# Attention by pairs of heads: one reciprocal and one evacuation for a pair, and another order of TensorE's step

## What was changed

The weights are scaled, turned and evacuated by pairs. VectorE adds the costs of both heads of pair n, then takes one reciprocal for the four sums of pair n-1 and scales both its heads. ScalarE evacuates both banks of pair n-2 in one instruction of 768 columns, once both heads are turned, and then does the exponentials of pair n. TensorE's step n becomes: scores of pair n+2, products of pair n-1, turn both heads of pair n. Both heads' turns now wait for the evacuation of the pair before. In the last step one block of the output product (was two) lies ahead of the last turn, and two (was one) ahead of the last pair's products. The compressed branch's turn moves behind the turns of pair 1.

```diff
@@ TensorE
-                    pe.wait_ge(s["prT_ready"], cum(l, "prT_ready", j - 1))
+                    pe.wait_ge(s["prT_ready"], cum(l, "prT_ready", j // 2))
                 for c in range(0, 3 * P, P):
                     m = nc.tensor.transpose(ps[:, 2 + j % 2, c:c + P], pr[:, j % BUF_W, c:c + P], ident)
...
-                pe.wait_ge(s["prT_ready"], cum(l, "prT_ready", 2 * n + 2))
+                pe.wait_ge(s["prT_ready"], cum(l, "prT_ready", n + 1))
...
             for n in range(NHD // 2):
-                turn_weights(2 * n)
                 if n + 2 < NHD // 2:
                     scores(n + 2)
                 if n >= 1:
                     weigh(n - 1)
-                if n == 1:
-                    turn_compressed()
+                turn_weights(2 * n)
                 if n == LAST:
...
-                    out_product(0, 0, 0, 2)
+                    out_product(0, 0, 0, 1)
                 turn_weights(2 * n + 1)
-            out_product(0, 0, 2, 3)
+                if n == 1:
+                    turn_compressed()
+            out_product(0, 0, 1, 3)
             weigh(LAST)
@@ ScalarE
-            def evac_weights(j):
-                act.wait_ge(s["turnedP"], cum(l, "turnedP", j + 1))
-                if j >= 4:
-                    act.wait_ge(s["summed"], cum(l, "summed", j // 2 - 1))
-                A(prT[:, j % 4, :], ps[:, 2 + j % 2, 0:3 * P], ACT.Copy).then_inc(s["prT_ready"], 1)
+            def evac_weights(n):
+
+                act.wait_ge(s["turnedP"], cum(l, "turnedP", 2 * n + 2))
+                if n >= 2:
+                    act.wait_ge(s["summed"], cum(l, "summed", n - 1))
+                b = 2 * (n % 2)
+                A(prT[:, b:b + 2, :], ps[:, 2:4, 0:3 * P], ACT.Copy).then_inc(s["prT_ready"], 1)
...
-            for step in range(NHD + LAG):
-                if step >= LAG:
-                    evac_weights(step - LAG)
-                if step < NHD:
-                    weights(step)
+            for n in range(TURNS + LAG):
+                if n >= LAG:
+                    evac_weights(n - LAG)
+                if n < TURNS:
+                    weights(2 * n)
+                    weights(2 * n + 1)
@@ VectorE
-            def scale_weights(j):
+            def scale_weights(n):
+
+                j0 = 2 * n
+                dve.wait_ge(s["expd"], cum(l, "expd", 2 * (j0 + 2)))
+                c.add(V.reciprocal(wgt[:, j0:j0 + 2, :], den[:, j0:j0 + 2, :]))
+                c.wait()
+                scale_head(j0)
+                scale_head(j0 + 1)
...
-            for step in range(NHD + 1):
-                if step < NHD:
-                    add_cost(step)
-                if step >= 1:
-                    scale_weights(step - 1)
-                if step == 2:
+            for n in range(TURNS + 1):
+                if n < TURNS:
+                    add_cost(2 * n)
+                    add_cost(2 * n + 1)
+                if n >= 1:
+                    scale_weights(n - 1)
+                if n == 1:
                     compressed_weights()
-                if step == 3:
                     used(dve, l, P_VA)
                     V.tensor_copy(va[:, 1, :], ps[:, 1, :]).then_inc(s["va_dve"], 1)
```

More of the change, by code:

```diff
@@ L177 @@
     cexp_in=1, cexp=1, cprob=1, cturn=1, cturned=1, score=24, costed=48, expd=48, scaled=24, turnedP=24,
-    prT_ready=24, summed=12, oT_dve=2, oT_act=2, wo_out=2, cost_made=16, blk_zero=1, hid_turned=1,
+    prT_ready=12, summed=12, oT_dve=2, oT_act=2, wo_out=2, cost_made=16, blk_zero=1, hid_turned=1,
     hidT_ready=1, x_added=4, logitsT=1, bias_out=1, bias_ready=1, logitsT_ready=1, routed=1, rank_in=1, ranked=1, counted=1, gexp_in=1, gexp=1,
@@ L395, in build_trunk @@
         NHD = len(HEADS)
-        LAG = 4
+        LAG = 2
+        TURNS = NHD // 2
         def pair_tile(n):
@@ L1054, in evac_out @@
                   ).then_inc(s["oT_act"], 1)
-            for step in range(NHD + LAG):
-                if step >= LAG:
-                    evac_weights(step - LAG)
-                if step < NHD:
-                    weights(step)
-                if step == 0:
+            for n in range(TURNS + LAG):
[4 more added lines that the diff above has]
+                    weights(2 * n + 1)
+                if n == 0:
                     act.wait_ge(s["cexp_in"], cum(l, "cexp_in", 1))
                     A(cs[:], cs[:], ACT.Exp, scale=-1.0).then_inc(s["cexp"], 1)
-                if step == LAG + 3:
+                if n == LAG + 1:
                     act.wait_ge(s["cturn"], cum(l, "cturn", 1))
@@ L1067, in act_layer @@
                       ).then_inc(s["cturned"], 1)
-                if step == 2 * WHOLE[1] + LAG + 1:
+                if n == WHOLE[1] + LAG + 1:
                     evac_out(1)
@@ L1344, in add_cost, with scale_head @@
                                            low[:, j, t:t + 1]).then_inc(s["costed"], 1)
-            def scale_weights(j):
+            def scale_weights(n):
[5 more added lines that the diff above has]
+                scale_head(j0 + 1)
+            def scale_head(j):
                 kind, h = HEADS[j]
-                dve.wait_ge(s["expd"], cum(l, "expd", 2 * (j + 1)))
-                c.add(V.reciprocal(wgt[:, j, :], den[:, j, :]))
-                c.wait()
                 for t in range(TT):
@@ L1399, in dve_layer @@
             compressed_costs()
-            for step in range(NHD + 1):
-                if step < NHD:
-                    add_cost(step)
-                if step >= 1:
-                    scale_weights(step - 1)
-                if step == 2:
+            for n in range(TURNS + 1):
[5 more added lines that the diff above has]
+                if n == 1:
                     compressed_weights()
-                if step == 3:
                     used(dve, l, P_VA)
                     V.tensor_copy(va[:, 1, :], ps[:, 1, :]).then_inc(s["va_dve"], 1)
-                if step == 2 * WHOLE[0] + 4:
+                if n == WHOLE[0] + 2:
                     evac_out(0)
-                if step == 2 * WHOLE[2] + 4:
+                if n == WHOLE[2] + 2:
                     evac_out(2)
```

## The program it belongs to

```python
# branch "a": 8 heads, dilated patterns (a count of visits per key goes in as a log)
s = einsum('bhqd,bhqjd->bhqj', qb, kg) * scale - m * dist
num / den                                   # softmax over the visited keys
# branches "s" and "w": 8 query heads over 2 key/value heads
p = softmax(where(okk, q @ ks * scale - m * dist, NEG)); o_s = p @ vs
p = softmax(where(wok, q @ kw * scale - m * wdist, NEG)); o_w = p @ vw
# compressed branch, with its own keys and values
return g0 * o_cmp + g1 * o_s + g2 * o_w
...
o = concatenate([oa, ob]); return o @ w_out
```

## Where the time went without the edit

| what | value |
|---|---|
| time, median of 3 runs | 838.88 us (838.72 to 839.02) |
| the profiled execution: its own time, its span | 838.09 us, 836.2 us |
| busy share of the span: PE, DVE, ACT | 98%, 32%, 18% |
| mean granted clock of TensorE | 0.997 of full speed |
| TensorE's waits for ScalarE's L1049 ahead of L696, whole span | 1.4 us, 2 times |
| busy in the 5 us from 105 to 110 us: PE, DVE, ACT | 5.00, 4.89, 5.00 us |
| busy in the 5 us from 120 to 125 us: PE, DVE, ACT | 4.27, 4.85, 4.43 us |
| pairs of layer 0, from the first turn to the last product | 96.23 to 130.94 us in the chain of waits |
| products of pair 4 and of pair 9 begin | 109.92 us, 123.80 us |

### Its profile

One profiled execution on the slowest core, in us unless ns is written; L12 is line 12 of the kernel. 1 busy time (PEld: TensorE's weight loads), 2 busy tenths in 40 slices (PEclk: granted clock), 3 DMA queues, 4 the chain that ended last, 5 costly groups with the idle time before them and its releaser, 6 DMA issues.

```text
span 836.2 us, 10366 instructions
## 1 busy us (share of the span) xinstructions
PE 818.8 (98%) x4242; PEld 443.5 (53%) x4242; DVE 270.5 (32%) x864; ACT 149.8 (18%) x409; POOL 19.0 (2%) x26
## 2 busy tenths in 40 slices
PE   8999999899999999999999999998999999999996
PEld 8987664453444434434498866544444344434342
DVE  2411690322121323233250138514211122413234
ACT  3010591210001000101211018602000010000111
POOL 1000000000001010000000000000000000100000
PEclk9999999999999999999999999999999999999998
DMA  9995306769999999999545822193999999999901
GB/s 374 424 373 195 113 2 279 274 246 423 426 430 425 429 425 427 426 424 425 222 168 186 355 101 102 25 394 135 411 426 430 429 427 426 424 426 428 419 13 50
DMA packets 21649, 262.10 MB, mean 313 GB/s; under 512 B 3069, under 2 KB 3069, under 8 KB 6112
## 3 DMA queue, kind: packets, MB, share of 16 engines
q1 hardware_dynamic: 19296, 254.72, 73.7%
q10 hardware_dynamic: 1152, 5.24, 1.6%
q0 software_dynamic: 1152, 1.46, 0.5%
HBM read 259.95 MB, written 4.19 MB: 316 GB/s over the span
## 4 chain that ended last, share of the span: by engine, by line
PE 92%; DVE 2%; issue 2%; ACT 2%; DMA 1%; SPq 0%; POOLq 0%; POOL 0%; ACTq 0%
PE ps L852 26%; PE ps L891 13%; PE ps L499 11%; PE ps L806 7%; PE ps L717 7%; PE ps L945 5%; PE ps L506 4%; PE ps L815 4%; PE ps L525 3%; PE ps L670 2%; PE ps L696 1%; PE ps L783 1%; DMA ring<-w_in_dram 1%; PE ps L586 1%; PE ps L655 1%
## 5 line engine op out<-in xcount | busy, mean ns | idle before, releaser
L852 PE MATMUL ps<-ring,work 128*64 128x512 f32 x736 | 160.8, 593 | 0.0
L852 PEld LDWEIGHTS ps<-ring,work 128*64 128x64 f32 x736 | 52.7, 137 | 104.1 <-issue 103.6
L499 PE MATMUL ps<-hT,ring 128*128 128x256 f32 x416 | 90.7, 380 | 0.0
L499 PEld LDWEIGHTS ps<-hT,ring 128*128 128x128 f32 x416 | 78.8, 190 | 11.3 <-issue 0.8
L806 PEld LDWEIGHTS ps<-work,hT 128*128 128x128 f32 x512 | 59.0, 192 | 12.6 <-issue 12.6
L891 PE MATMUL ps<-ring,work 128*64 128x512 f32 x288 | 64.0, 596 | 0.0
L806 PE MATMUL ps<-work,hT 128*128 128x128 f32 x512 | 62.6, 278 | 0.0
L717 PE MATMUL ps<-ring,hT 128*128 128x512 f32 x128 | 57.2, 597 | 0.0
L945 PE MATMUL ps<-ring,hT 128*128 128x512 f32 x128 | 55.4, 592 | 0.0
L891 PE MATMUL ps<-work 128*64 128x512 f32 x224 | 49.8, 595 | 0.0
L1042 ACT ACTIVATE work<-work 128x128 f32<-128x128 f32 x96 | 42.8, 449 | 11.7 <-DVE work L1342 11.7
(11 more groups left out here) (215 smaller groups left out, 787.3 us busy)
## 6 DMA issues: line engine op xcount, KB each, us to landing
ring<-w_expert_up_dram SPq DMA_DIRECT2D x24, 2048.0 KB, 22.8
ring<-w_expert_gate_dram SPq DMA_DIRECT2D x22, 2048.0 KB, 19.6
ring<-w_expert_down_dram SPq DMA_DIRECT2D x18, 2048.0 KB, 28.6
work<-w_expert_down_dram SPq DMA_DIRECT2D x14, 2048.0 KB, 22.3
ring<-w_in_dram SPq DMA_DIRECT2D x9, 2048.0 KB, 15.2
costs<-w_expert_gate_dram SPq DMA_DIRECT2D x6, 2048.0 KB, 25.7
ring<-w_out_dram SPq DMA_DIRECT2D x4, 2048.0 KB, 9.1
work<-w_expert_gate_dram SPq DMA_DIRECT2D x4, 2048.0 KB, 19.7
```

What stands on the lines that cost most here:

```text
L499: m = mm(ps[:, bank, c:c + SEQ], w[:, k, col:col + P], hT[:, k, :], start=(k == 0), stop=(k == KT - 1))
L852: m = mm(ps[a * CAP:(a + 1) * CAP, b, :], xg[:, k, a * CAP:(a + 1) * CAP], w2[:, a, kp, :], start=(k == 0), stop=(k == KT - 1))
```

## Measured

About level: a run takes 0.24% more time than it did.

| | before | after |
|---|---|---|
| median of the runs | 838.72 us (13 runs) | 840.72 us (13 runs) |
| ratio, 95% interval | 1 | 1.0024 [1.0015, 1.0032] |
| the profiled execution: its own time, its span | 838.09, 836.2 us | 840.89, 839.1 us |

A forecast was written before the change was run, and what follows sets the result against it. TensorE was taken to bound nearly everywhere, coupled with VectorE and ScalarE in the pairs' stage. Pairs' 0.7 us and a few tenths at the beginning, less the last steps, made 1 us a layer, 2 in all: 837.0 us, range 834.2 to 839.8.

The forecast's parts named there:

- the ring: Pairs' stage: turns wait for the previous pair's eviction; eviction 0.83, products 0.58 + 0.22, turns 0.66 to 0.94, hand-offs: 2.5 us.
- the pairs' stage is where the time moves: Pairs' stage, TensorE, VectorE and ScalarE coupled: 1 us a layer gained; other stages follow TensorE and keep their length.
- VectorE loses 0.19 us a pair: Pairs' stage, VectorE: one reciprocal fewer a pair, with its 0.19 us wait; its pair falls from 2.66 to about 2.47 us.
- one eviction of 768 columns saves ScalarE 0.1 us: Pairs' stage, ScalarE: one joint eviction estimated at 0.83 us against 0.94 us for two; about 0.1 us a pair at most.
- The hand-offs: Pairs' stage: passing work between engines, put at about 0.2 us of the 2.5 us from eviction, products and turns.
- the sum over the pairs: Pairs' stage: "s" and "w" pairs average about 2.7 us against 2.78; with beginning and last steps, 1 us a layer gained.
- eight pairs gain about 0.7 us a layer: Pairs' stage: eight "s" and "w" pairs at about 2.7 us against 2.78 gain about 0.7 us a layer.
- the last steps give some back: End of the pairs' stage: the last two steps have no scores hiding under the eviction and lose some; no size given.
- The gain at the beginning: Start of the pairs' stage: scores no longer queue behind a turn, gaining a few tenths of a us a layer.
- The way to the other side that was named: Pairs' stage: turns at 0.94 us and late joint scaling make pairs 2.9 us, 841.3 us; slower by over 0.2% given 0.18.

## Review

### Why the prediction was wrong

Main cause. The change lost 2.0 us (838.72 to 840.72 us), because a pair's turned weights are now evacuated in one instruction of 0.81 us that can begin only after the second turn, and the pair's products and the next pair's turns wait for its end. TensorE's open waits for it grew from 1.4 to 4.4 us over the two layers. With the evacuation of each head put back alone, everything else left changed, the kernel took 838.30 us, which is level with before. That experiment shows the cause. With the evacuation left joint, but 0.43 us of independent products of the compressed branch moved ahead of the wait, it took 838.68 us, so the waits could also be filled.

A smaller part is a piece of work in the wrong place. The change also moved ScalarE's evacuation of a finished output bank (0.48 us) one pair later, into the ring. With that one line put back the kernel took 840.19 us, and 0.34 us a layer less in the trace.

Point by point:

- That the pairs' stage is where the time moves, and that the other stages keep their length, held: each layer lost 1.13 us between the last matmul of the values' projection and the last pair's products, and the two together are 2.3 us, near the 2.0 us of the medians.
- That VectorE loses 0.19 us a pair nearly held: one reciprocal and its wait take 0.21 us (106.67 to 106.88) in place of two times 0.19 us, so 0.17 us less. That this would set the pace did not. With VectorE by heads again in the changed kernel, all intervals of the pairs up to the eighth stayed the same within 0.01 us, and the last ones grew by 0.1 us in all. That kernel took 841.65 us, so the saving may be worth something, and its size stays open. VectorE was read as a limit because it was busy for 4.89 of 5 us. Busy isn't binding.
- That one eviction of 768 columns saves ScalarE 0.1 us against two of 384 compared durations (0.83 us against 0.94 us). The one took 0.81 us, but instructions on ScalarE overlap: from its start to the next instruction's start it holds the engine 0.71 us (112.25 to 112.96), and one of 384 columns holds it 0.37 us (112.39 to 112.76 before). So it saves 0.03 us. In return a pair's data come 0.81 us after the last turn and not 0.48 us.
- The ring of eviction, products and turns was foreseen at 2.5 us, and 2.9 us for an "s" pair (one that also has the compressed branch's products). It measured 2.58 and 3.01 us in undisturbed pairs, so the mechanism was right and the sum 0.1 us short. The turns were put in at the lower end of their range, 0.66 us, and took 0.81 us. The products were put in at 0.58 + 0.22 us, with an overlap with the scores that is gone when they wait; they took 0.65 + 0.22 us. The hand-offs were put at 0.2 us and took about 0.1 us. TensorE's own work for such a pair takes 2.47 us, measured with the evacuation by heads, so the ring binds by 0.11 us at nearly every pair.
- The step that failed is the sum over the pairs: "eight pairs gain about 0.7 us a layer" and "the last steps give some back". It had three faults. First, it set 2.7 us, the mean of as many "s" pairs as "w" pairs, against 2.78 us before, which was measured over three "s" and two "w" pairs. By the forecast's own 2.9 and 2.5 us those five have a mean of 2.74 us, so half of the gain was never there, and by the measured 3.01 and 2.58 us it is 2.84 us, a loss. Second, the sum left out ScalarE's evacuation of a finished output bank, which the change had moved ahead of a pair's evacuation: the interval of pairs 5 to 6 grew by 0.43 us. With both of these it took 14.54 / 5 = 2.91 us a pair from pair 4's products to pair 9's. Third, the last steps, which have no scores to cover the evacuation, were given no price. From pair 9's products to pair 11's it takes 7.20 us against 6.27 us, 0.93 us more. About 0.65 us of that lie ahead of pair 10's products, which have 0.90 us of open wait. That term was there in words, and it was the largest of all.
- The gain at the beginning was forecast at "a few tenths", since the scores no longer queue behind a turn. The beginning did get 0.39 us shorter in each layer, but it is no gain: the turn of one head has left it and now stands between the products of pairs 10 and 11, where it takes 0.28 us more (4.62 against 4.34 us, from first products to first products). The number was right, and the other end of it was missed.
- The way to the other side that was named (pairs of 2.9 us, 841.3 us) came near in time and in the mean of pairs 4 to 9. Its two reasons were wrong: the turns took 0.81 us and not 0.94 us, and they aren't late for VectorE's joint scaling. TensorE's timeline of the pairs after shows no open wait for it, and the idle time ahead of all turns that is put down to the scaling is 1.0 us in the whole kernel, 0.7 us before. That it came near is luck.

The Trainium skill, in "Perfetto Trace Analysis", section "Optimizing Scalar/DVE Operations", has both halves of this: "Grouping and performing larger operations can improve throughput if the engine is saturated", but "If Scalar/Vector aren't saturated, but are causing bubbles on other engines, breaking up instructions may allow work to be completed sooner". The measurements agree with the second half. ScalarE was not saturated in the changed kernel: it stood for 0.46 us ahead of the evacuation at 112.25 us and again at 123.78 us, waiting for the turns. Split again, the evacuation let TensorE go on sooner, and the kernel took 838.30 us and not 840.72 us.

### What to carry to other kernels

When two instructions are made one, price it twice: by what it saves the engine from start to start, and by what it adds between the first input that is ready and the first consumer that could go on. Here 0.03 us saved stood against about 0.33 us of delay. Walk through the last steps of such a pipeline one by one, since the work that covers a hand-off in the middle has run out there, and count every foreign piece of work that an engine does between two links of the ring. Where a hand-off must stand open, put independent work of the bound engine ahead of the wait: it gave 2.0 us here for moving one line. And compare two means only over the same pairs: a mix of long and short ones can make a gain that isn't there.

### What the runs showed that was not expected

- The parts of the change don't add up. VectorE's grouping alone on the kernel before took 852.97 us and TensorE's order alone 851.03 us, 14.4 and 12.4 us more than before, yet the three parts together cost 2.0 us, and the order and VectorE's grouping with both evacuations of a pair side by side, but separate, took 838.30 us. With work orders fixed on three engines, one engine's new order makes a ring with the old order of the others. An experiment that does one part alone then measures that ring, and not the part's share; undoing one part of the changed kernel isolated it better.
- In the chain of waits the first group of a pair's products takes 0.65 us where TensorE has waited and 0.58 us where it has not, while the timeline has 0.65 us for both. The 0.07 us are the overlap with the matmuls ahead, which the chain books to those. A ring that is added up from the pieces of a chain in which nothing waited comes out short by such overlaps.
- A change that moves work between the two ends of a pipeline shows as a gain at one and a loss at the other. Here a head's turn left the beginning (0.39 us less) and came back at the end (0.28 us more). Only the whole stage tells what the change is worth.
